# Hybrid streaming encoder on 8 cores: the relative table, W_out's rows, two branch projections and TensorE's idle matmuls moved

## The chip, the cores and the metric

One Trainium2 chip; the program runs on its 8 cores, each with two of the sixteen 128-row blocks of the sequence. The metric is device time in microseconds of the slowest core, the median of several runs.

## What is computed

One layer, x (2048 x 1024), all in float32 accuracy (the kernel splits each operand into a high and a low float16 half and makes three products, high by high, high by low, low by high):

```python
h = rms_norm(x, g_pre)
z = h @ w_in + b_in        # qa ka va ga | qf kf vf gf fz | ma mb
ya = swa_sink_attention(qa, ka, va, sinks, rel_bias) * silu(ga)   # window of 2 chunks, T5 bias
yb = forgetting_attention(qf, kf, vf, log_sigmoid(fz)) * silu(gf) # causal, all earlier frames
merged = sigmoid(ma) * (ya @ w_branch_a) + sigmoid(mb) * (yb @ w_branch_b)
out = x + rms_norm(merged @ w_out, g_post)
```

## The kernel before

Each core needs the keys and values of branch B of the whole sequence, but queries, gates and results of its own 256 rows only. x comes in pieces of one or two tiles (pieces 0 and 1 are the core's own), weights in panels of 128 columns, staged in float32 and split: the high half by ScalarE or GpSimd, the low half by VectorE or GpSimd (`low_part`, L1269; GpSimd L949 to L961).

The order of all work is one list, `Schedule.steps`, made by hand. Every engine's program walks the same list and takes what is its own: `split` (both halves of a panel; SyncE uses the same step to issue the load of the panel `WST` = 3 further on, in `load_w`, behind a wait for the low half of the panel whose place it takes), `job` (a projection on TensorE: 24 matmuls for 8 blocks of the sum and 3 products), `first` (the part of a job that can run before its last input is there), `pass` (one of the five parts of the first values job), `evac` (results out of PSUM). `late_lo` names panels whose low half VectorE makes at a `lo` step instead of at the `split`.

At the start TensorE runs `keep_busy` (matmuls of `ones` into bank 7, L1504) twice, 8 and 6 of them; float32 matmuls leave two records each. Then come the values jobs of the core's own tiles (`first_pass`, L1617), the sum of squares of piece 2 (L1543), the step `rel`, and the four keys jobs of the own tiles (L1619). In `rel` TensorE multiplies the bias table by a one-hot matrix (L1737), ScalarE copies the row (L1055) and SyncE stores it. The table's DMA is the last of the initial group in SyncE's program (L834). After that the dense part runs: values and keys of all other tiles (L1585, L1592), then the attention of eight heads with the gate and merge-gate projections between, to about 342 us.

The end has eight channel blocks d. For each: job `br d` (24 matmuls of 256 columns, both branches, L1560), VectorE's products with the gates (L1254), their sum (L1259), ScalarE's high half (L1124), VectorE's low half (L1261), and `out d`, 12 matmuls of 512 columns with W_out's row block d (L1719). The split of `br d+3` stands behind `br d`, that of W_out row d+2 too. W_out's rows have a stage of their own of `WST_OUT` = 4 places over the queries' memory: rows 0 and 1 are loaded behind the last `bias`, rows 2 and 3 in the split steps of rows 0 and 1:

```python
elif st[0] == "split" and st[1][0] == "wout":
    if st[1][1] < WST_OUT // 2:
        load_w_out(st[1][1] + WST_OUT // 2)
    if st[1][1] == WST_OUT // 2:
        sp.dma_start(x_nat...); sp.dma_start(g_row...)
    load_w_out(st[1][1] + WST_OUT)
```

Around the last y (step `y`, VectorE; `y_hi`, ScalarE; `y_lo`, VectorE L1465) TensorE runs the last two merge-gate jobs and three quarters of `br 0`. Last come squares, root, gain and the sum with x, and four stores.

Of the kernel before, what the change touches and what calls it, by code (L numbers as in the profile page):

```python
# [36 lines left out]
KT = D // P  # L37
# [103 lines left out]
WST_OUT = 4  # L141
# [17 lines left out]
class Schedule:  # L159


    def __init__(self):
        self.steps, self.jobs, self.panels, self.turns = [], [], [], []
        self.ring = {}
        add = self.steps.append
# [71 lines left out]
        for _ in range(3):  # L237
            add(("pass", ("v", 0, 0)))
        add(("columns", 1))
        add(("lo", ("v", 1)))  # L240
        split(("v", 2))
        job(("ss", 1))
# [60 lines left out]
        for step in range(H + 1 + max(behind for _, behind, _ in ORDER)):  # L303
            for kind, behind, g in ORDER:
# [3 lines left out]
                if kind in ("first", "job", "evac", "split"):  # L308
                    if g < FILL[h]:
                        j = own[own.index(("gate", 1, 0)) + FILL_FIRST + FILL_EARLY + sum(FILL[:h]) + g]  # L310
                        if kind == "first":
                            add(("first", j))
                        elif kind == "job":
                            self.jobs.append(todo.pop(0))
                            add(("job", j))
                        elif kind == "evac":
                            add(("evac", j))
                        else:
                            if j[0] == "gate":
                                add(("gated", j))  # L320
                            split_ahead()
                elif kind in ("YT", "y", "y_hi", "y_lo"):

                    if h == H - 1:

                        if kind == "YT":
                            add(("evac", last[0]))
                            split_ahead()
                            add(("job", last[1]))
                            self.jobs.append(todo.pop(0))  # L330
                            add(("first", last[2]))
                        elif kind == "y":
                            self.jobs.append(todo.pop(0))
                            add(("job", last[2]))
                            add(("first", ("br", 0)))
                    if h % 2:
                        (turn if kind == "YT" else add)((kind, h // 2))
                    if h == H - 1:
                        if kind == "y_hi":
                            add(("evac", last[1]))  # L340
                        elif kind == "y_lo":
                            split_ahead()
                            add(("evac", last[2]))
                            split_ahead()
                elif kind == "T":
                    if (h, g) == (H - 1, 3):
                        last = todo[0:3]
                        self.jobs.append(todo.pop(0))
                        add(("job", last[0]))
                    turn((kind, h, g))  # L350
                else:
                    if (kind, h, g) == ("PV", H - 1, SWA):
                        add(("first", last[1]))
                    add((kind, h, g))
                    if (kind, h, g) == ("bias", 0, 1):
                        split_ahead()

                    if kind == "S" and h == 0 and g in range(1, 2 * FILL_EARLY, 2):
                        self.jobs.append(todo.pop(0))
                        add(("job", self.jobs[-1]))  # L360
                    elif kind == "max" and h == 0:
                        for j in self.jobs[-FILL_EARLY:]:
                            add(("evac", j))
                            add(("gated", j))
                            split_ahead()
# [54 lines left out]
def build(nc, x_tiles, x_natural, x_own, w_v, w_p, data_c, shape_c, rel_c, offsets, g_post, out):  # L420
# [131 lines left out]
    with ExitStack() as ctx:  # L552
# [8 lines left out]
        rel_loaded = sem("rel_loaded")  # L561
# [212 lines left out]
        def _(sp):  # L774
# [47 lines left out]
            load_w(1)  # L822
            load_x(1)
            sp.dma_start(offs[:, :], offsets).then_inc(offsets_loaded, 16)
            load_w(2)
            load_w(3)
            load_w(4)
# [3 lines left out]
            load_x(2)  # L831
            load_w(6)
            load_w(7)
            sp.dma_start(rel[:, :], rel_c).then_inc(rel_loaded, 16)  # L834
            with nc.allow_non_contiguous_dma(reason="rows of the band"):
                for st in plan.steps:
                    if st[0] == "rel":
# [3 lines left out]
                        sp.dma_start(e_dram.rearrange("(h q) -> h q", h=H)[:, 0:REP * NREL].rearrange("h (r n) -> h r n", n=NREL),  # L841
                                     eb[:, :].unsqueeze(1).to_broadcast([H, REP, NREL])).then_inc(eb_stored, 16)
                    elif st[0] == "split" and st[1][0] == "wout":
                        if st[1][1] < WST_OUT // 2:
                            load_w_out(st[1][1] + WST_OUT // 2)
                        if st[1][1] == WST_OUT // 2:
                            sp.dma_start(x_nat[:, :, :], x_own.rearrange("(t p) d -> p t d", p=P)).then_inc(tail_loaded, 16)
                            sp.dma_start(g_row[:, :], g_post).then_inc(tail_loaded, 16)
                        load_w_out(st[1][1] + WST_OUT)
                    elif st[0] == "split" and plan.stage_no[st[1]] + WST >= 8:  # L850
                        load_w(plan.stage_no[st[1]] + WST)
                    elif st[0] == "hilo" and 4 <= st[1] + 2 < len(PIECES):
                        load_x(st[1] + 2)
# [645 lines left out]
        def _(pe):  # L1499
# [225 lines left out]
            off = {}  # L1725
            for st in plan.steps:
                if st == ("norm", 0):
                    keep_busy(6)
                if st[0] == "pass":
                    first_pass(st[1], False)  # L1730
                elif st == ("norm", 1):
# [152 lines left out]
```

## Time and profile before

| | us |
|---|---|
| median of 3 runs (396.82 to 397.26) | 397.15 |
| the profiled execution's own time | 395.93 |
| its span, slowest core (7) | 394.2 |
| spans of the eight cores | 389.7 to 394.2 |
| TensorE busy, core 7 | 374.1 (95%) |
| VectorE, ScalarE, GpSimd busy | 260.9, 209.2, 90.6 |

The profile is that of core 7. A line of the timeline joins equal instructions that follow one another; a matmul's end is modelled, so starts are the safer reading. PEld is the load of weights into TensorE, SPq SyncE's issue of a DMA. "Idle before" names the engine or DMA whose event ended the wait.

### The profile page before, as it was taken

Reading aid. Unit: us, or ns where it says so; the run is one execution under the profiler, and the core shown is the slowest. Engines: PE = TensorE matmul, PEld = TensorE weight load, DVE = VectorE, ACT = ScalarE, POOL = GpSimd, SP = SyncE. Lnnn points to the kernel's source line nnn. Section 1 sums busy time; section 2 is a strip of 40 time slices with the busy share of each in tenths; the row PEclk is TensorE's granted clock in tenths of the full one; section 3 lists DMA queues with packets and bytes.
Section 4 is the critical chain, followed back from the end, with each engine's and each line's share of the span. In section 5 each row is a group of like instructions: output and inputs, shape, how many; then the busy total and the mean of one; then the engine's idle time right before and its main releaser. Section 6 shows DMA issues by size and latency. Waiting matters only on the chain.

```text
span 394.2 us, 8302 instructions; the slowest of 8 cores (389.7 to 394.2 us)
## 1 busy us (share of the span) xinstructions
PE 374.1 (95%) x3169; PEld 290.5 (74%) x3169; DVE 260.9 (66%) x662; ACT 209.2 (53%) x445; POOL 90.6 (23%) x100
## 2 busy tenths in 40 slices
PE   6779999999999999999999999999999999998994
PEld 6666888556886468864688888889888988865651
DVE  4944876337453645453327569998899996777775
ACT  4564673725553353523335446766677757544623
POOL 1379200400431130402020035321231313000000
PEclk9896999999999999999999999999999999999998
DMA  7998666151246031110230456675565526179402
GB/s 210 323 334 278 190 250 226 53 214 53 103 166 231 37 106 55 56 53 2 44 39 28 141 153 228 221 218 164 192 204 167 172 67 255 56 210 304 180 2 106
DMA packets 18208, 60.04 MB, mean 152 GB/s; under 512 B 2010, under 2 KB 3578, under 8 KB 18170
## 3 DMA queue, kind: packets, MB, share of 16 engines
q1 hardware_dynamic: 18170, 59.51, 46.3%
q8 instruction: 26, 0.43, 0.4%
q14 instruction: 12, 0.10, 0.1%
HBM read 58.23 MB, written 1.28 MB: 151 GB/s over the span
## 4 chain that ended last, share of the span: by engine, by line
PE 68%; DVE 15%; DMA 6%; issue 4%; ACT 3%; SPq 3%; DVEq 0%; ACTq 0%
PE bank L1592 36%; PE bank L1585 19%; DMA rel<-rel 5%; PE bank L1619 3%; DVE probs_t L1433 3%; PE bank L1704 3%; PE bank L1656 2%; DMA w_out_stage<-w_p 2%; DVE w_ring L1269 2%; DVE scores_odd L1397 1%; SPq L803 1%; ACT w_ring L1090 1%; DVE branch_products L1254 1%; DVE w_out L1269 1%; PE bank L1681 1%
## 5 line engine op out<-in xcount | busy, mean ns | idle before, releaser
L1585 PE MATMUL bank<-wv,h_chunks 128*128 128x260 f16 x672 | 76.6, 274 | 0.0
L1592 PE MATMUL bank<-h_own,w_ring 128*128 128x256 f16 (+1 forms) x648 | 76.6, 275 | 0.0
L1592 PE MATMUL bank<-h_chunks,wk 128*128 128x512 f16 (+1 forms) x384 | 74.1, 352 | 0.0
L1585 PEld LDWEIGHTS bank<-wv,h_chunks 128*128 128x128 f16 x672 | 65.7, 98 | 9.7
L1592 PEld LDWEIGHTS bank<-h_own,w_ring 128*128 128x128 f16 x648 | 62.5, 98 | 9.3
L1592 PEld LDWEIGHTS bank<-h_chunks,wk 128*128 128x128 f16 x384 | 37.5, 98 | 33.9
L1211 DVE SCALAR_TENSOR_TENSOR keys<-bank,bias,keys 64x512 f16<-64x512 f32 (+1 forms) x40 | 25.7, 643 | 46.9 <-ACT keys L1019 46.4
L1019 ACT ACTIVATE keys<-bank,bias 64x512 f16<-64x512 f32 (+1 forms) x40 | 23.9, 597 | 51.0 <-PE bank L1592 45.9
L1269 DVE SCALAR_TENSOR_TENSOR w_ring<-w_stage,w_ring 128x1024 f16<-128x1024 f32 x34 | 41.7, 1225 | 5.2 <-ACT w_ring L1090 4.3
L1153 ACT ACTIVATE probs_t<-bank 128x512 f16<-128x512 f32 x40 | 23.6, 590 | 25.2 <-PE bank L1704 25.2
L1433 DVE SCALAR_TENSOR_TENSOR probs_t<-bank,probs_t 128x512 f16<-128x512 f32 x40 | 26.9, 682 | 3.6 <-ACT probs_t L1153 3.6
L1012 ACT ACTIVATE values<-bank 128x256 f16<-128x256 f32 x32 | 12.2, 380 | 31.0 <-PE bank L1585 30.9
L928 POOL TENSOR_TENSOR h_chunks<-x_stage,h_chunks 128x2048 f16<-128x2048 f32 x5 | 20.4, 4075 | 33.8 <-ACT h_chunks L1110 33.8
L1199 DVE SCALAR_TENSOR_TENSOR forget_z<-bank,data 128x4 f32<-128x4 f32 x32 | 5.2, 163 | 30.9 <-ACT values L1012 30.5
L1327 DVE SCALAR_TENSOR_TENSOR x_stage<-x_stage,data,bank 128x256 f32<-128x256 f32 (+1 forms) x64 | 24.6, 456 | 0.1
L1719 PE MATMUL bank<-w_out,merged 128*128 128x512 f16 x96 | 21.9, 379 | 2.6 <-DVE merged L1261 2.5
L949 POOL TENSOR_SCALAR w_ring<-w_stage 128x1024 f16<-128x1024 f32 x15 | 17.8, 1185 | 25.4 <-DMA w_stage<-w_p 14.9
L937 POOL COPY q<-q 64x256 f16<-64x256 f16 x16 | 6.3, 395 | 69.7 <-ACT q L1026 42.2
L1656 PE MATMUL bank<-keys,q 128*128 128x128 f16 (+3 forms) x112 | 21.4, 295 | 0.0
L1090 ACT ACTIVATE w_ring<-w_stage 128x1024 f16<-128x1024 f32 x19 | 20.0, 1052 | 0.3
L1719 PEld LDWEIGHTS bank<-w_out,merged 128*128 128x128 f16 x96 | 9.1, 98 | 13.4 <-issue 3.9
L1560 PE MATMUL bank<-y_t,w_ring 128*128 128x256 f16 x144 | 16.5, 272 | 0.9 <-DVE w_ring L1269 0.9
(182 smaller groups left out, 637.7 us busy)
## 6 DMA issues: line engine op xcount, KB each, us to landing
w_stage<-w_p SPq DMA_DIRECT2D x44, 512.0 KB, 4.8
x_stage<-x_tiles SPq DMA_DIRECT2D x16, 512.0 KB, 6.3
c_row<-forget_c SPq DMA_DIRECT2D x8, 576.0 KB, 5.0
x_rows_early<-x_natural SPq DMA_DIRECT2D x8, 512.0 KB, 8.1
w_out_stage<-w_p SPq DMA_DIRECT2D x8, 512.0 KB, 8.2
x_rows<-x_natural SPq DMA_DIRECT2D x7, 512.0 KB, 8.8
c_row<-forget_c SPq DMA_DIRECT2D x8, 448.0 KB, 4.6
w_stage_early<-w_v SPq DMA_DIRECT2D x2, 520.0 KB, 8.5
```

The costliest lines, as they stand in the source:

```text
L928: pool.tensor_tensor(by_tile(h_of(c, 1), cols), x_piece(p), by_tile(h_of(c, 0), cols), ALU.subtract).then_inc(h_lo, 1)
L1019: ins = act.activation(k_st[rows, 2 * i + odd, cols], src[rows, 0:cols.stop - cols.start], ACT.Identity, bias=bias(b32, "kf", i, rows))
L1090: act.activation(w_parts(panel)[0], w_in_stage(panel), ACT.Copy, scale=SC_W).then_inc(w_hi, 1)
L1153: act.activation(pt[:, v % RING, 0, 0:n], tp[t % 2][:, 0:n], ACT.Copy, scale=SC_P).then_inc(pt_hi, 1)
L1211: ins = dve.scalar_tensor_tensor(out=k_st[other, 2 * i + odd, cols], in0=src[rows, 0:cols.stop - cols.start], scalar=bias(b32, "kf", i, ro ...
L1269: dve.scalar_tensor_tensor(out=w_parts(panel)[1], in0=w_in_stage(panel), scalar=SC_W, in1=w_parts(panel)[0], op0=ALU.mult, op1=ALU.subtrac ...
L1327: dve.scalar_tensor_tensor(out=x_k, in0=x_k, scalar=data[:, D_G + k:D_G + k + 1], in1=inverse, op0=ALU.mult, op1=ALU.mult).then_inc(normed ...
L1433: dve.scalar_tensor_tensor(out=pt[:, v % RING, 1, 0:n], in0=tp[t % 2][:, 0:n], scalar=SC_P, in1=pt[:, v % RING, 0, 0:n], op0=ALU.mult, op1 ...
L1585: ins = pe.matmul(dst[:, 0:2 * VP], h_of(c, a)[:, k, t * P:(t + 1) * P], wv16[:, b, k, 2 * g * VP:2 * (g + 1) * VP], **flags)
L1592: ins = pe.matmul(dst[:, 0:n_cols], w[a][:, k, :], h_of(c, b)[:, k, 0:n_cols], **flags)
L1656: ins = pe.matmul(to, q16[:, 1, part, h, cols], k_st[:, h, s0 * P:(s0 + b - a) * P], start=part == 0, stop=part == 1 and not mask)
L1719: ins = pe.matmul(out_bank[t][half][:, :], m16[:, a, k, t * P:(t + 1) * P], w_out16[:, k, b, half * D // 2:(half + 1) * D // 2], start=k = ...
```

## The change

The table's DMA is issued right behind the offsets. In the list, the fourth pass of the first values job goes ahead of the second column sums; `br 1` is split together with `br 0`, its low half made behind `y_hi`, and three quarters of job `br 1` follow those of `br 0`. Loads of W_out rows 2 and 3 move into the split step of `br 0`; x_own and g_post are issued behind the load of row 7. `keep_busy(6)` becomes 10, then a wait for the normed first tile, then 3 more. No line of GpSimd's program is touched.

```diff
--- before.py
+++ after.py
@@ -237,6 +237,7 @@
         for _ in range(3):
             add(("pass", ("v", 0, 0)))
         add(("columns", 1))
+        add(("pass", ("v", 0, 0)))
         add(("lo", ("v", 1)))
         split(("v", 2))
         job(("ss", 1))
@@ -326,6 +327,8 @@
                         if kind == "YT":
                             add(("evac", last[0]))
                             split_ahead()
+                            self.late_lo.append(("br", 1))
+                            split_ahead()
                             add(("job", last[1]))
                             self.jobs.append(todo.pop(0))
                             add(("first", last[2]))
@@ -337,9 +340,10 @@
                         (turn if kind == "YT" else add)((kind, h // 2))
                     if h == H - 1:
                         if kind == "y_hi":
+                            add(("first", ("br", 1)))
+                            add(("lo", ("br", 1)))
                             add(("evac", last[1]))
                         elif kind == "y_lo":
-                            split_ahead()
                             add(("evac", last[2]))
                             split_ahead()
                 elif kind == "T":
@@ -822,6 +826,7 @@
             load_w(1)
             load_x(1)
             sp.dma_start(offs[:, :], offsets).then_inc(offsets_loaded, 16)
+            sp.dma_start(rel[:, :], rel_c).then_inc(rel_loaded, 16)
             load_w(2)
             load_w(3)
             load_w(4)
@@ -831,7 +836,6 @@
             load_x(2)
             load_w(6)
             load_w(7)
-            sp.dma_start(rel[:, :], rel_c).then_inc(rel_loaded, 16)
             with nc.allow_non_contiguous_dma(reason="rows of the band"):
                 for st in plan.steps:
                     if st[0] == "rel":
@@ -841,13 +845,14 @@
                         sp.dma_start(e_dram.rearrange("(h q) -> h q", h=H)[:, 0:REP * NREL].rearrange("h (r n) -> h r n", n=NREL),
                                      eb[:, :].unsqueeze(1).to_broadcast([H, REP, NREL])).then_inc(eb_stored, 16)
                     elif st[0] == "split" and st[1][0] == "wout":
-                        if st[1][1] < WST_OUT // 2:
-                            load_w_out(st[1][1] + WST_OUT // 2)
-                        if st[1][1] == WST_OUT // 2:
+                        load_w_out(st[1][1] + WST_OUT)
+                        if st[1][1] == KT - 1 - WST_OUT:
                             sp.dma_start(x_nat[:, :, :], x_own.rearrange("(t p) d -> p t d", p=P)).then_inc(tail_loaded, 16)
                             sp.dma_start(g_row[:, :], g_post).then_inc(tail_loaded, 16)
-                        load_w_out(st[1][1] + WST_OUT)
                     elif st[0] == "split" and plan.stage_no[st[1]] + WST >= 8:
+                        if st[1] == ("br", 0):
+                            for k in range(WST_OUT // 2, WST_OUT):
+                                load_w_out(k)
                         load_w(plan.stage_no[st[1]] + WST)
                     elif st[0] == "hilo" and 4 <= st[1] + 2 < len(PIECES):
                         load_x(st[1] + 2)
@@ -1725,7 +1730,9 @@
             off = {}
             for st in plan.steps:
                 if st == ("norm", 0):
-                    keep_busy(6)
+                    keep_busy(10)
+                    pe.wait_ge(normed_h, KT)
+                    keep_busy(3)
                 if st[0] == "pass":
                     first_pass(st[1], False)
                 elif st == ("norm", 1):
```

## Rows read from the trace of the kernel before

**Rows 1.** The page: granted clock in 40 slices; chain that ended last, share by line

```profile
PEclk9896999999999999999999999999999999999998
...
PE bank L1592 36%; PE bank L1585 19%; DMA rel<-rel 5%; PE bank L1619 3%; DVE probs_t L1433 3%; PE bank L1704 3%; PE bank L1656 2%; DMA w_out_stage<-w_p 2%; DVE w_ring L1269 2%; DVE scores_odd L1397 1%; SPq L803 1%; ACT w_ring L1090 1%; DVE branch_products L1254 1%; DVE w_out L1269 1%; PE bank L1681 1%
```

**Rows 2.** The list of cores: span and mean granted clock

```profile
core 0: 391.9 us, clock 0.989
...
core 7: 394.2 us, clock 0.983
```

**Rows 3.** Timeline, core 7, TensorE: start, duration, what, [idle before <- releaser]

```profile
10.87 0.63 PE L1617 MATMUL bank<-wv,h_own 128*128 128x130 f16 x8 [2.71 <-ACT h_own L1096]
...
20.30 6.39 PE L1617 MATMUL bank<-wv,h_own 128*128 128x260 f16 x64 [1.04 <-ACT h_own L1096]
26.75 0.67 PE L1543 MATMUL bank<-diagonal,ones 128*128 128x256 f32 x2
29.35 1.23 PE L1737 MATMUL bank<-rel 32*8 32x320 f32 x2 [1.93 <-DMA rel<-rel]
30.51 13.36 PE L1619 MATMUL bank<-h_own,wk 128*128 128x256 f16 x96
43.70 0.50 PE L1585 MATMUL bank<-wv,h_chunks 128*128 128x260 f16 x3
```

**Rows 4.** Timeline, core 7, SyncE's queue at the start

```profile
11.16 0.64 SPq L834 DMA_DIRECT2D rel<-rel  x1
```

**Rows 5.** Timeline, core 0, TensorE, 20 to 44

```profile
27.48 0.60 PE L1543 MATMUL bank<-diagonal,ones 128*128 128x256 f32 x2
29.67 0.70 PE L1737 MATMUL bank<-rel 32*8 32x320 f32 x2 [1.59 <-DMA rel<-rel]
30.30 10.65 PE L1619 MATMUL bank<-h_own,wk 128*128 128x256 f16 x96
40.80 2.82 PE L1585 MATMUL bank<-wv,h_chunks 128*128 128x260 f16 x24
```

**Rows 6.** Stretches, core 7; the third number from the right is the granted clock

```profile
30.00:32.00 2.00, 2.00 (x10) 1.03 (x9) 2.00 (x7) 0.62 (x2) 1.97 (x1) 0.50 1.02 360
36.00:38.00 2.00, 2.00 (x20) 1.77 (x18) 0.97 (x2) 1.96 (x3) 1.89 (x3) 0.98 0.69 172
```

**Rows 7.** Timeline, core 7, VectorE from 342 on: `y_lo`, low halves of `br`

```profile
343.37 0.69 DVE L1465 TENSOR_TENSOR y_t<-y_gated,y_t 128x512 f16<-128x512 f32 x1 [0.70 <-ACT y_t L1165]
...
344.67 2.54 DVE L1269 SCALAR_TENSOR_TENSOR w_ring<-w_stage,w_ring 128x1024 f16<-128x1024 f32 x2 [0.62 <-ACT w_ring L1090]
```

**Rows 8.** Timeline, core 7, SyncE, TensorE and ScalarE, 347 to 359

```profile
347.61 2.30 SPq L810 DMA_DIRECT2D w_out_stage<-w_p  x4
...
354.24 2.78 PE L1560 MATMUL bank<-y_t,w_ring 128*128 128x256 f16 x24
...
354.47 1.06 ACT L1090 ACTIVATE w_out<-w_out_stage 128x1024 f16<-128x1024 f32 x1 [2.47 <-DMA w_out_stage<-w_p]
...
358.96 2.75 PE L1719 MATMUL bank<-w_out,merged 128*128 128x512 f16 x12 [1.94 <-DVE merged L1261]
```

**Rows 9.** Timeline, core 0, TensorE's `out 1`

```profile
356.55 2.75 PE L1719 MATMUL bank<-w_out,merged 128*128 128x512 f16 x12 [1.73 <-DVE merged L1261]
```

**Rows 10.** Timeline, core 7: piece 2 and the last key low half

```profile
29.53 3.21 DVE L1327 SCALAR_TENSOR_TENSOR x_stage<-x_stage,data,bank 128x256 f32<-128x256 f32 x8
...
33.26 2.12 POOL L961 TENSOR_TENSOR wk<-w_stage,wk 128x1024 f16<-128x1024 f32 x1
...
36.82 1.91 ACT L1110 ACTIVATE h_chunks<-x_stage 128x2048 f16<-128x2048 f32 x1
...
38.77 2.29 DVE L1341 TENSOR_TENSOR h_chunks<-x_stage,h_chunks 128x2048 f16<-128x2048 f32 x1 [0.95 <-ACT h_chunks L1110]
```

**Rows 11.** Stretches, core 7; second number from the right is the DMA engines' share

```profile
334.00:342.00 8.00, 7.74 (x92) 7.06 (x90) 5.73 (x15) 3.41 (x6) 0.95 (x2) 1.00 0.12 47
```

**Rows 12.** DMA issues: count, KB each, us from issue to landing

```profile
g_post<-g_post SPq DMA_DIRECT2D x1, 512.0 KB, 13.7
```

## The prediction

> **What bounds the kernel now.** I first read the chain of waits [rows 1]: most of it is TensorE on its own projections, with one foreign piece, the DMA of the table `rel`, at 5%, and a smaller one, the W_out stage. The clock line beside it (a digit for each 9.86 us) is full nearly everywhere, with an 8 in the second slice and a 6 in the fourth. The list of cores [rows 2] says how far each core can fall before another one is the slowest: core 7 ends at 394.2, core 0 at 391.9. The time is that of the last core, so I make the sum for both. (The six others, done in the same way, come out between them or below.)
>
> At the start the reader is to see in TensorE's timeline [rows 3] a queue that has finished the sums of squares of piece 2 at 27.42 (26.75 + 0.67) and then stands until 29.35 for `rel`, whose DMA was issued at 11.16 [rows 4], behind all loads of the start. The keys block (96 matmuls) starts at 30.51 and takes 13.2 us to the next job at 43.70. On core 0 [rows 5] the same block takes 10.5 (30.30 to 40.80). The stretches [rows 6] tell the difference: on core 7 the granted clock is 0.50, the lower level (1.2 GHz), at 30 to 32 and back at 0.98 only by 36 to 38.
>
> From 43.70 to 342 TensorE is nearly always busy, and all that it waits for there moves with it. So a microsecond saved before it should arrive at 342.
>
> At the end [rows 7, 8], W_out's third row is late: its load is issued only with the group at 347.61, because SyncE first waits for the splits of three branch panels; ScalarE stands 2.47 us for it at 354.47, VectorE's low half comes behind that, the merged values of channel block 1 behind that, and TensorE starts `out 1` at 358.96 where it had finished `br 3` at 356.86 (354.24 + 2.62, 24 matmuls at the 0.109 us that the keys block has on core 0): a hole of 2.10, reported as 1.94. On core 0 the report is 1.73 [rows 9], so with the same 0.16 the hole is 1.89.
>
> **The change, part by part.** *The table sooner.* Its issue moves from behind 8 staged weight panels to just behind the offsets, at about 4.2 us; all later initial issues move back by its 0.64 us [rows 4]. Its 32 x 328 numbers are under a tenth of a panel of 512 KB, so the loads behind it lose little but that. How long it takes from issue to landing is bounded by its present 18.1 (29.3 - 11.2), for in the changed kernel fewer loads stand ahead of it: landed by 22.3 at the latest, ahead of 27.42. So `rel` costs TensorE only its two matmuls, 0.63 as on core 0 [rows 5], and the keys block begins at 27.42 + 0.63 = 28.05 on core 7, at 28.08 + 0.63 = 28.71 on core 0: 2.46 and 1.59 us sooner.
>
> *What is late next.* The last low half of the key weights is there at 35.38 (33.26 + 2.12) [rows 10]; the fourth job wants it in its last third, at 28.05 + 7.9 + 1.75 = 37.7. VectorE's norm of piece 2 ends at 32.74, then come ScalarE's 1.91 and VectorE's 2.29 [rows 10]: 36.9, wanted at 28.05 + 10.5 = 38.55. Both fit, with 1.6 to 2.3 us to spare; behind that no transfer is tight.
>
> *The clock.* The low stretch began right behind the hole before `rel`, which is gone. I take the block at full clock, 10.5 us: the next job starts at 38.55 on core 7, 5.15 sooner, and at 39.21 on core 0, 1.59 sooner. Bounds: nothing of the 2.7 us returns, or all of it.
>
> *21 unread matmuls (14 before) and a pass moved.* Seven more fill the hole that ends at 10.87 [rows 3]: four behind the first six, three behind the norm (done by about 9.7, so they end by 10.5 at the higher level). They read `ones` and write a bank nobody reads, and nothing waits for them except what stands behind them, which waits for ScalarE until 10.87: cost 0, at the lower level some tenths, which the range holds. The fourth pass of the first values job (8 matmuls of 130 columns) moves ahead of the second column sums: 0.45 us at the higher level, 0.9 at the lower. Between the sums and what reads them VectorE has the low half of panel 1 in its queue (1.2 us, as the others of its kind [rows 7]), so at the higher level the pass costs nothing and at the lower up to 0.9; from below, a low stretch before 16 that disappears gives core 0 up to 0.7 back. I take 0, between the two.
>
> *W_out rows in pairs.* Loads 2 and 3 are issued in the step of `br 0`'s split, behind the last merge-gate split, at about 333 instead of 347.6. Core 7's DMA engines are 0.12 busy from 334 to 342 [rows 11], so the megabyte is there by 341 even at the 6.9 us that the late one took (354.47 - 347.61). It stands ahead of `br 3` in SyncE's queue, which waits until 341.3 anyway. The hole of 2.10 (core 0: 1.89) goes. x_own and g_post move behind load 7, to about 359. With g_post's 13.7 us [rows 12] they land near 374; their first reader comes after the last output matmul, later than 380 (at 356.1 there are still 28 us of TensorE work). Cost 0, with 7 us of cover.
>
> *Two projections ahead.* ScalarE's high half of `br 1` falls into its idle time before the last y (cost 0). VectorE's low half, 1.27, now stands ahead of `y_lo`, which waited 0.70 for ScalarE [rows 7]: `y_lo` is 0.5 late, but one low half is gone from behind it. Four low halves of some 1.2 from 344.67 on [rows 7] ended at 349.5 ahead of the first merge; now three, started 0.4 later, at 345.1: 348.8. That is 0.7 sooner, and TensorE, which has three quarters of `br 0` and `br 1` to do meanwhile, loses nothing. After that VectorE's chain (two low halves 2.45, the products, the merged sum and its low half) is no longer than TensorE's 5.2 a block (36 matmuls), so 2.10 + 0.7 = 2.8 on core 7 and 1.89 + 0.7 = 2.6 on core 0 reach the end.
>
> *GpSimd.* No line of its program is in the diff; I cost that part of the description at nothing.
>
> **Sum.** Core 7: 394.2 - 5.15 - 2.8 = 386.2. Core 0: 391.9 - 1.6 - 2.6 = 387.7, now the last. The span falls by 6.5, and the profiled time of 395.93 to 389.4. The three plain runs have a median of 397.15, 1.2 above that execution, so the forecast is 390.6.
>
> **Rivals.**
> *The clock falls at the keys all the same.* For: core 0 had such a hole (1.59) and kept the full clock [rows 5], so the hole alone does not decide. Against: after the change there is hardly a hole between 20.3 and 28 (20.30 + 6.39 = 26.69, and 26.75). Core 7 then keeps the 2.7 us loss and 0.5 on `rel`: 386.2 + 3.2 = 389.4, time 392.3. Chance 0.15.
> *It falls elsewhere.* The moved pass no longer fills the pause behind the second sums: over 1 us there and 1.04 before 20.3 [rows 3]. A low stretch in the 64 matmuls from 20.3 costs the last core what the one at 30 cost, 1.5 to 2.7: 392.1 to 393.3. Chance 0.11. The Trainium skill (TensorE: Matmul & The Clock Gate, "What's actually happening") says that the gate's look at the activity is not tied to the kernel's start, so which matmuls run low shifts from run to run; by it, one of eight cores may be hit in any run. The trace agrees: the eight cores differ.
> *The table lands no sooner*, because transfers of one queue share the engines and not the order. Then only the tail is gained: 397.15 - 2.6 = 394.5. Chance 0.03, and 0.01 that the tail's gain is missing too, no change.
> *W_out still late*, by contention with `br 2`, or `first br 1` holding `br 0` back behind a late panel: the tail's 2.7 are missing, 393.3. Chance 0.06.
> *Slower than before.* The pauses between 15 and 20.3 let the clock fall before the values block and it stays low through it and the keys: 6.4 + 10.5 = 16.9 us more, counted from the new start. Core 7 would start its next job at 38.55 + 16.9 = 55.4, 11.7 later than now, less 2.8: 406. Since a low stretch costs half its length and the last core has 6.5 in hand, it turns slower than before from a low stretch of 13 us on; the longest seen lasts from some 30 to 36 [rows 6]. Chance 0.04.
>
> **Numbers.** Forecast 0.60, its own range 389.2 to 391.8 (core 0 with 0.7 back and without the 1.2 between plain and profiled runs at one end, the pass at the lower level at the other). Low end of the whole: 388.7. High end 393.0, which takes in the first rival and most of the second. Faster by over 0.2% (about what a measurement of this kernel can tell from no change) 0.95, within it 0.01, slower 0.04.
>
> **What would show it.** TensorE's first `rel` matmul right behind the sums of piece 2, at about 27.4, and a keys block of 10.5 us at clock 1.0 on all cores: right. A wait for ScalarE or VectorE's `h_chunks` before the first values job behind the keys (38.6): cover too thin. ScalarE's third W_out high half with no wait for a DMA, and `out 1` directly behind `br 3`: right. `y_lo` more than 1 us later, or a wait for `g_post`: the tail's account is wrong. The forecast fails if the last core is one whose clock fell where it did not before.

## The result, and the profile after

The changed kernel takes 388.09 us (median of 4 runs, 387.77 to 388.31), the kernel before beside it 397.2 (396.82 to 398.77). The ratio is 0.9763 [0.9735, 0.979]: 9.1 us faster. The sum had a fall of 6.5, to 390.6; the result lies 0.6 below the low end of the range (388.7). Direction and places were right, the size was too small.

The page and the list of cores of the changed kernel, against [rows 1, 2]. The page is that of the slowest core, which is now core 2. Most line numbers are 5 higher than before (L1597 is L1592, L1724 is L1719), that of `rel` 7 (L1744 is L1737), those of SyncE's loads 4 (L807 is L803).

```profile
PEclk9999999999999999999999999999999999999999
...
PE bank L1597 36%; PE bank L1590 19%; DMA w_stage<-w_p 5%; DVE probs_t L1438 3%; PE bank L1709 3%; PE bank L1661 2%; DVE w_out L1274 2%; DVE w_ring L1274 2%; ACT w_ring L1095 2%; DVE scores_odd L1402 2%; DVE branch_products L1259 1%; PE bank L1686 1%; DVE w_spare L1274 1%; PE bank L1594 1%; SPq L807 1%
```

```profile
core 0: 386.0 us, clock 0.998
...
core 2: 386.6 us, clock 0.998
...
core 7: 384.7 us, clock 0.999
```

The `rel` DMA and the W_out stage have gone from the chain; the load of a weight panel, `w_stage`, has taken the place of `rel` with the same 5%. The 8 and the 6 have gone from the clock line. Core 7, the last one before, is now the first, and the eight cores lie within 1.9 us instead of 4.5. Timeline of core 7, TensorE and SyncE's issue of `rel`, against [rows 3, 4]:

```profile
4.08 0.32 SPq L829 DMA_DIRECT2D rel<-rel  x1
...
16.68 2.42 PE L1622 MATMUL bank<-wv,h_own 128*128 128x130 f16 x32 [1.45 <-DVE wv L1274]
19.86 6.39 PE L1622 MATMUL bank<-wv,h_own 128*128 128x260 f16 x64 [0.76 <-ACT h_own L1101]
26.09 0.67 PE L1548 MATMUL bank<-diagonal,ones 128*128 128x256 f32 x2
26.69 0.70 PE L1744 MATMUL bank<-rel 32*8 32x320 f32 x2
27.32 10.65 PE L1624 MATMUL bank<-h_own,wk 128*128 128x256 f16 x96
37.81 2.82 PE L1590 MATMUL bank<-wv,h_chunks 128*128 128x260 f16 x24
```

Core 0, TensorE, against [rows 5]:

```profile
20.32 6.39 PE L1622 MATMUL bank<-wv,h_own 128*128 128x260 f16 x64 [0.93 <-ACT h_own L1101]
...
27.07 0.70 PE L1744 MATMUL bank<-rel 32*8 32x320 f32 x2
27.70 10.65 PE L1624 MATMUL bank<-h_own,wk 128*128 128x256 f16 x96
38.19 2.82 PE L1590 MATMUL bank<-wv,h_chunks 128*128 128x260 f16 x24
```

`rel` waits for nothing, and the keys block takes 10.49 on both cores (on all eight). On core 0 the block of 64 values matmuls ahead of it is 0.94 sooner too. This is the same block in the kernel before, and the stretch 14 to 16 of core 0, first before and then after:

```profile
21.26 6.39 PE L1617 MATMUL bank<-wv,h_own 128*128 128x260 f16 x64 [0.87 <-issue]
...
14.00:16.00 2.00, 2.00 (x11) 1.73 (x10) 2.00 (x4) 1.07 (x1) 0.00 (x0) 0.50 0.97 331
```

```profile
14.00:16.00 2.00, 1.03 (x10) 0.84 (x8) 2.00 (x4) 1.24 (x2) 0.00 (x0) 1.00 1.00 316
```

The stretches of core 7 show the clock that stood at 0.50 in [rows 6]:

```profile
30.00:32.00 2.00, 2.00 (x21) 1.79 (x19) 1.97 (x6) 0.98 (x3) 2.00 (x2) 1.00 0.98 350
```

The end on core 7, against [rows 7, 8]: SyncE's second pair of W_out rows, VectorE's `y_lo`, TensorE's `out 0`, `br 3` and `out 1`, then the DMA of g_post against [rows 12].

```profile
326.58 0.90 SPq L814 DMA_DIRECT2D w_out_stage<-w_p  x2
...
337.56 0.68 DVE L1470 TENSOR_TENSOR y_t<-y_gated,y_t 128x512 f16<-128x512 f32 x1
...
344.54 2.75 PE L1724 MATMUL bank<-w_out,merged 128*128 128x512 f16 x12 [0.18 <-DVE merged L1266]
...
347.13 2.78 PE L1565 MATMUL bank<-y_t,w_ring 128*128 128x256 f16 x24
...
349.75 2.75 PE L1724 MATMUL bank<-w_out,merged 128*128 128x512 f16 x12
```

```profile
g_post<-g_post SPq DMA_DIRECT2D x1, 512.0 KB, 8.9
```

`out 1` starts 2.62 behind the start of `br 3`, so directly behind its end. g_post, issued at 353.06, lands by 362.0, and nothing waits for it. One wait is new: TensorE's sum of squares of piece 3 waits for `diagonal`, which VectorE makes from that piece's reciprocal roots. This is core 2, ScalarE, VectorE and TensorE:

```profile
27.77 1.06 ACT L1095 ACTIVATE wk<-w_stage 128x1024 f16<-128x1024 f32 x1 [2.46 <-DMA w_stage<-w_p]
...
29.54 3.21 DVE L1332 SCALAR_TENSOR_TENSOR x_stage<-x_stage,data,bank 128x256 f32<-128x256 f32 x8
...
39.98 1.23 DVE L1274 SCALAR_TENSOR_TENSOR w_ring<-w_stage,w_ring 128x1024 f16<-128x1024 f32 x1
...
41.13 0.15 DVE L1301 RECIPROCAL rms<-rms 128x2 f32<-128x2 f32 x1
...
41.32 0.48 DVE L1308 TENSOR_SCALAR diagonal<-ident,rms 128x128 f32<-128x128 f32 x2
...
41.95 0.67 PE L1548 MATMUL bank<-diagonal,ones 128*128 128x256 f32 x2 [1.00 <-DVE diagonal L1308]
```

The chain that ended last leads through this wait. It starts with the load of the third key panel, which lands at 27.75 and for which ScalarE waits 2.46; behind it ScalarE copies the values that VectorE waits for, and so VectorE's norm of piece 2 starts at 29.54 (1.77 behind the start of ScalarE's high half, as on all eight cores before; 27.76 and 29.53 on core 7). So by this chain, with the table's wait gone, the load of this panel is what TensorE comes to wait for next, through ScalarE and VectorE; no run moves that load.

Stretch by stretch, as a mean over the eight cores of each profiled execution (differences of the starts in the timelines):

| us | keys start | keys block | to br 0 | br 0 to out 0 | out 0 to the end | span |
|---|---|---|---|---|---|---|
| before | 30.04 | 11.70 | 298.81 | 9.15 | 42.31 | 392.01 |
| after | 27.68 | 10.49 | 298.92 | 8.21 | 40.33 | 385.62 |

That is 2.36 + 1.21 + 0.94 + 1.98 = 6.49, less 0.11 in the middle: 6.4 us. The time fell by 9.1. The experiments were to find the rest.

(In some executions a few cores are held at a granted clock of 0.81: where this lasts for a large part of the run, the execution is left out of every time below, and such cores are left out of the means over a profile's cores; in `proj_only` four cores are held so from about 360 on, and its times are upper bounds.)

### The profile page after: what moved, and what is told of

Read it like the earlier page. It is cut to its first block, busy times and chain, and to the rows that moved or that the text cites. A ratio compares the mean times of both kernels' runs of the same rounds, so it can differ in the third digit from the quotient of the medians.

```text
span 386.6 us, 8330 instructions; the slowest of 8 cores (384.7 to 386.6 us)
## 1 busy us (share of the span) xinstructions
PE 370.8 (96%) x3183; PEld 290.3 (75%) x3183; DVE 260.8 (67%) x662; ACT 209.0 (54%) x445; POOL 86.8 (22%) x100
## 4 chain that ended last, share of the span: by engine, by line
PE 65%; DVE 18%; ACT 5%; issue 5%; DMA 5%; SPq 2%; DVEq 0%; ACTq 0%
PE bank L1597 36%; PE bank L1590 19%; DMA w_stage<-w_p 5%; DVE probs_t L1438 3%; PE bank L1709 3%; PE bank L1661 2%; DVE w_out L1274 2%; DVE w_ring L1274 2%; ACT w_ring L1095 2%; DVE scores_odd L1402 2%; DVE branch_products L1259 1%; PE bank L1686 1%; DVE w_spare L1274 1%; PE bank L1594 1%; SPq L807 1%
## 5 line engine op out<-in xcount | busy, mean ns | idle before, releaser
L1597 PE MATMUL bank<-h_own,w_ring 128*128 128x256 f16 (+1 forms) x648 | 76.6, 275 | 0.0
L1597 PE MATMUL bank<-h_chunks,wk 128*128 128x512 f16 (+1 forms) x384 | 74.1, 352 | 0.0
L1597 PEld LDWEIGHTS bank<-h_own,w_ring 128*128 128x128 f16 x648 | 62.6, 98 | 9.3
L1597 PEld LDWEIGHTS bank<-h_chunks,wk 128*128 128x128 f16 x384 | 37.5, 98 | 33.9
L1724 PE MATMUL bank<-w_out,merged 128*128 128x512 f16 x96 | 21.9, 379 | 0.5 <-DVE merged L1266 0.5
L1686 PE MATMUL bank<-values,probs_t 128*128 128x128 f16 x136 | 16.9, 220 | 0.8 <-DVE probs_t L1438 0.8
L1724 PEld LDWEIGHTS bank<-w_out,merged 128*128 128x128 f16 x96 | 9.2, 98 | 11.0 <-issue 1.2
```

Source lines behind the costliest of these rows:

```text
L1597: ins = pe.matmul(dst[:, 0:n_cols], w[a][:, k, :], h_of(c, b)[:, k, 0:n_cols], **flags)
L1686: pe.matmul(acc_bank[h % 2][:, out_at], pt[:, v % RING, 0, r * P:(r + 1) * P], vals.rearrange("p a n -> p (a n)"), start=first, stop=False)
L1724: ins = pe.matmul(out_bank[t][half][:, :], m16[:, a, k, t * P:(t + 1) * P], w_out16[:, k, b, half * D // 2:(half + 1) * D // 2], start=k = ...
```

## The experiments

Two quantities are followed beside the time. The *mean span* is over all cores of a kernel's runs; the *last core* is the mean, over runs, of the longest span. The metric is the last core: in every run of every kernel here the time is that core's span plus 1.67 to 1.81.

| kernel | runs | mean span | last core | median time | ratio |
|---|---|---|---|---|---|
| before, beside the first four | 21 | 393.36 | 396.34 | 398.14 | |
| before_again | 9 | 393.35 | 395.88 | 397.40 | 0.999 [0.9965, 1.0015] |
| rel_only | 6 | 390.51 | 392.65 | 394.24 | 0.9922 [0.9897, 0.9946] |
| busy_only | 9 | 393.61 | 396.77 | 398.47 | 1.0007 [0.9983, 1.003] |
| tail_only | 6 | 389.29 | 391.23 | 392.69 | 0.9886 [0.9852, 0.9921] |
| before, beside the next four | 11 | 392.20 | 395.67 | 397.86 | |
| wout_only | 5 | 389.39 | 391.16 | 392.38 | 0.989 [0.9837, 0.9943] |
| proj_only | 10 | 390.52 | 393.67 | 395.56 | 0.9945 [0.9911, 0.9979] |
| no_pass | 3 | 385.55 | 386.63 | 388.46 | 0.9767 [0.9705, 0.9829] |
| no_busy_pass | 4 | 385.65 | 386.73 | 388.14 | 0.9759 [0.9709, 0.9808] |
| before, beside the last four | 7 | 392.73 | 395.76 | 397.64 | |
| fill_both | 4 | 390.70 | 392.75 | 394.70 | 0.9919 [0.9894, 0.9944] |
| busy_tail | 3 | 388.72 | 391.57 | 393.50 | 0.989 [0.9863, 0.9918] |
| after_again | 2 | 385.69 | 386.25 | 387.95 | |
| split_later | 2 | 385.17 | 387.00 | 388.76 | |
| after | 4 | 385.63 | 386.32 | 388.09 | 0.9763 [0.9735, 0.979] |

### The kernel before, once more

No edit.

> The kernel before, unchanged, for the spans of all cores in every execution. Theory A (what lies between the profiled 395.93 and the plain median 397.15 is the lower clock level, which falls on other cores and for longer in some executions): the time stands 1.7 us over the longest span in every execution, the longest span moves between some 394 and 397, and in each execution the core with the longest span is among those with the lowest mean clock. Theory B (a plain execution carries 1.2 us more around its span): the longest spans stay near 394.2 and the time stands 2.9 over them.

Theory A holds. The time is 1.67 to 1.81 over the longest span throughout, and in 45 of all 48 runs of the kernel before, beside this batch and the later ones, the last core is among the three with the lowest mean clock. Beside the first four kernels, 21 runs of before have a last core of 394.2 to 397.7. The profiled execution of the forecast, whose last core is 394.2, is as low as the lowest of them. This repeat also showed something that the first profile did not, a fall of the clock near 360. Core 0 of it, TensorE around `out 1`, and the stretch 362 to 364:

```profile
354.97 2.78 PE L1560 MATMUL bank<-y_t,w_ring 128*128 128x256 f16 x24
360.48 4.44 PE L1719 MATMUL bank<-w_out,merged 128*128 128x512 f16 x12 [2.72 <-DVE merged L1261]
```

```profile
362.00:364.00 2.00, 2.00 (x7) 0.60 (x6) 1.97 (x5) 0.00 (x0) 0.00 (x0) 0.50 0.96 279
```

The 12 matmuls take 4.44 instead of 2.75, behind a wait of 2.72 instead of the 1.94 of [rows 8]. This core ran 396.7.

### The table alone

```diff
             sp.dma_start(offs[:, :], offsets).then_inc(offsets_loaded, 16)
+            sp.dma_start(rel[:, :], rel_c).then_inc(rel_loaded, 16)
...
-            sp.dma_start(rel[:, :], rel_c).then_inc(rel_loaded, 16)
```

> Before, with the table's DMA behind the offsets and nothing else. Theory A (the hole before the table's matmul makes the clock fall at the keys): the keys block takes 10.5 us at the full level on all cores and starts 1.6 to 2.5 sooner; spans 388 to 390.3, time 392.0. Theory B (the thirteen unread matmuls hold the clock there): the hole is gone and the keys block still runs at 1.2 GHz in part on several cores, 12 to 13 us; time 394 to 395. In both the values jobs at 12 to 16 us still show the lower level.

Mean span 2.85 below before, ratio 0.9922. All cores start the keys block without a wait for `rel`, and none falls at 30: the mechanism of theory A. Its time was missed: 394.24 instead of 392.0, a number that lay in the range of theory B. The last core still stands 2.1 above the mean; in the profile, cores 3 and 4 lose the clock in `out 1`, and both end at about 392.5. Core 3 shows what the forecast had named as a too thin cover, VectorE's `h_chunks` 0.77 late behind a keys block at full clock:

```profile
28.30 10.65 PE L1619 MATMUL bank<-h_own,wk 128*128 128x256 f16 x96
39.72 2.82 PE L1585 MATMUL bank<-wv,h_chunks 128*128 128x260 f16 x24 [0.77 <-DVE h_chunks L1341]
```

### The unread matmuls and the moved pass alone

```diff
         add(("columns", 1))
+        add(("pass", ("v", 0, 0)))
...
-                    keep_busy(6)
+                    keep_busy(10)
+                    pe.wait_ge(normed_h, KT)
+                    keep_busy(3)
```

> Before, with the unread matmuls (4 + 3 with their wait, instead of none) and the moved pass, and nothing else. Theory A: the hole of some 2 us before the table stays, the clock falls at the keys on most cores as before, and the time is 396.0 to 397.2. Theory B: the hole stays but no core's clock falls, all keys blocks take 10.5 and the time is about 393.5.

No difference in time (1.0007). The clock between 10 and 18 is full on 7 of 8 cores, where in the profile of before it fell on 7 of 8, and at 30 it falls on 7 of 8 all the same (6 of 8 in the profile of before). Core 7, timeline and stretch 30 to 32:

```profile
29.13 1.21 PE L1740 MATMUL bank<-rel 32*8 32x320 f32 x2 [2.33 <-DMA rel<-rel]
30.27 13.45 PE L1620 MATMUL bank<-h_own,wk 128*128 128x256 f16 x96
```

```profile
30.00:32.00 2.00, 2.00 (x10) 1.25 (x10) 2.00 (x7) 0.43 (x1) 2.00 (x2) 0.50 1.01 334
```

So the early busy time does not protect the keys block; the hole ahead of it matters.

### The end alone, and its two halves

`tail_only` has the diff's edits around `br 1` and all of W_out's. `wout_only` has the second kind alone:

```diff
-                        if st[1][1] < WST_OUT // 2:
-                            load_w_out(st[1][1] + WST_OUT // 2)
-                        if st[1][1] == WST_OUT // 2:
+                        load_w_out(st[1][1] + WST_OUT)
+                        if st[1][1] == KT - 1 - WST_OUT:
...
+                        if st[1] == ("br", 0):
+                            for k in range(WST_OUT // 2, WST_OUT):
+                                load_w_out(k)
```

`proj_only` has the first kind alone:

```diff
+                            self.late_lo.append(("br", 1))
+                            split_ahead()
...
+                            add(("first", ("br", 1)))
+                            add(("lo", ("br", 1)))
...
-                            split_ahead()
```

> Before, with both edits of the end (W_out rows 2 and 3 loaded in the split of br 0; br 1 split and begun ahead of the last y). The forecast's sum: 2.6 to 2.8 us sooner, 394.5. What the trace of the changed kernel points to: 3.3 (0.95 at out 0 instead of 0.7, 2.10 at the W_out wait, 0.3 at the very last wait), 393.9.

> Before, with the loads of W_out rows 2 and 3 in the split of br 0 and nothing else. The hole at out 1 (1.3 to 2.1 us) goes on all cores, and with it the fall of the clock behind it, which some cores show at 356 to 362 in the runs so far (2 us each): mean core span 2.3 to 2.6 below before's 393.4, time 3 below before. If the fall there has another cause, cores with the lower level at 350 to 362 remain and the mean falls by 1.9 only.

> Before, with br 1 split and begun ahead of the last y and nothing else. The three low halves end 0.7 to 0.95 sooner, and the late W_out load, whose issue stands behind them, is as much sooner: out 0 0.95 sooner, the hole at out 1 as long as before, so 0.7 to 0.95 on the mean core span; time 397.4 beside a before of 398.2. Rival: the hole takes the gain back, out 1 starts no sooner, no change.

| us, mean of the cores | br 0 to out 0 | out 0 to the end | waits at out 1 |
|---|---|---|---|
| before (profiled) | 9.15 | 42.31 | 0.95 to 1.94 |
| before_again | 9.16 | 43.00 | 1.13 to 2.72 |
| wout_only | 9.15 | 40.25 | none |
| proj_only | 8.21 | 42.02 | none (2 cores), 1.68 to 2.59 (6) |
| tail_only | 8.21 | 40.31 | none |

`proj_only` leaves W_out's row 2 where it was, and on six of its eight cores it is too late for `out 1`; core 2, TensorE:

```profile
351.68 2.78 PE L1563 MATMUL bank<-y_t,w_ring 128*128 128x256 f16 x24
357.06 4.44 PE L1722 MATMUL bank<-w_out,merged 128*128 128x512 f16 x12 [2.59 <-DVE merged L1264]
```

Where `out 1` waited for nothing, none of 66 cores of the profiles has a stretch at the lower level at 350 to 368; where it waited, 8 of 30 have one. So late rows cost 2.0 (42.31 - 40.33) where no clock falls, and 2.7 to 2.9 in the mean of executions with falls (43.00 and, in `rel_only` and `busy_only`, 43.2).

The stages came as expected, but all three kernels gained more than that: by their ratios `tail_only` 4.5 us where 2.6 to 3.3 were expected, `wout_only` 4.4 instead of 3, `proj_only` 2.2 instead of 0.7 to 0.95. In the mean span it is 4.1, 2.8 and 1.7; the rest is the last core, which stands 1.9 and 1.8 above the mean in the first two, 3.0 and 3.5 in the before beside them. In `proj_only` the two cores without a wait at `out 1` explain a part; the rest stays open.

### The changed kernel without the pass, and without pass and unread matmuls

`no_pass` is the changed kernel with the fourth pass back in its old place; `no_busy_pass` has `keep_busy(6)` back too.

> The changed kernel with its unread matmuls but the fourth pass back behind the second column sums. Theory A (the unread matmuls hold the clock, the pass does nothing): no lower level at 12 to 16, time 387.8 to 388.3. Theory B (the pass matters, because it takes 0.45 us of TensorE work out of the pause behind the sums or puts it into the one before): the level falls at 14 to 20 on some cores, time over 388.7.

> The changed kernel without the seven unread matmuls and without the moved pass (6 unread ones and the old order at the start). The forecast counted both at nothing: then 388.1, the changed kernel's time. Theory A now: the hole of 2.2 to 3.7 us before the first values job makes the clock fall at 12 to 16 on most cores, as it did in the run with the table alone; that makes the values block at 20 start later on cores where the fall lasts, mean core span 386.0 to 386.6 instead of 385.6, the last core at 387.5 to 388.5, time 389.2 to 390.2.

Both have the mean span of the changed kernel (385.55 and 385.65 beside 385.63) and its median within 0.4. So the seven matmuls and the pass are worth nothing that the time of so few runs shows. The expected 386.0 to 386.6 was missed: the clock fell at 12 to 16 on 3 of 8 cores of `no_busy_pass` and not on most (on 1 of 8 in `no_pass`, where none was expected). Where it falls there, the keys do come later: over the six profiles in which TensorE does not wait for `rel`, the 15 cores with such a fall start the keys block at 28.37 in the mean, the 33 others at 27.79, 0.57 later with a standard error of 0.18. Once it was more: core 7 of `no_busy_pass` ran 388.3, with a wait of 1.87 for the piece-2 `diagonal` and low stretches at 12 to 14 and 28 to 32 (its seven others ran 383.9 to 386.8):

```profile
27.77 0.67 PE L1547 MATMUL bank<-diagonal,ones 128*128 128x256 f32 x2 [1.87 <-DVE diagonal L1307]
28.37 1.18 PE L1741 MATMUL bank<-rel 32*8 32x320 f32 x2
29.47 11.81 PE L1623 MATMUL bank<-h_own,wk 128*128 128x256 f16 x96
```

That one execution does not show how often this comes.

### The holes filled, the data as late as before

This separates a hole in TensorE's work from the lateness of what it waits for: the kernel before, with unread matmuls in both holes.

```diff
                 elif st[0] == "rel":
+                    for _ in range(9):
+                        pe.matmul(sc[0][:, 0:P], ones[:, :], ones[:, :], start=True, stop=True)
                     pe.wait_ge(rel_loaded, 16)
...
                 elif st[0] == "out":
+                    if st[1] == 1:
+                        for _ in range(9):
+                            pe.matmul(job_bank(("br", 4))[:, 0:P], ones[:, :], ones[:, :], start=True, stop=True)
```

> The kernel before, with nothing moved, but nine unread matmuls of ones ahead of TensorE's wait for the table, and nine more behind br 3, ahead of out 1 (about 2.2 us each time at the higher level). Both waits stay as late as they are: the table and W_out's row 2 still come late. Theory A (the holes themselves let the clock fall, and the falls are what scatters the cores and lifts the last one): the keys block takes 10.5 us on all cores or all but one although it still starts at about 30, no core has a stretch at the lower level at 350 to 365, the gap from br 0 to out 0 stays 9.15; the mean core span falls by 1.0 to 2.0, the last core stands 1.0 to 2.0 above the mean instead of 2.5 to 3.3 (the stretch at 12 to 16 still has its falls), and the median time falls by 2.0 to 3.5 us (ratio 0.991 to 0.995). Theory B (the clock falls by a cause of its own, at these moments whatever TensorE does): 5 or more of 8 cores still have a keys block over 11, and the ratio is 1.000 or a little above, since the filling can only delay.

Core 7, TensorE, at the table, at `out 1`, and the stretch 30 to 32:

```profile
27.63 2.17 PE L1737 MATMUL bank<-ones 128*128 128x128 f32 x18
29.73 0.70 PE L1739 MATMUL bank<-rel 32*8 32x320 f32 x2
30.36 10.65 PE L1619 MATMUL bank<-h_own,wk 128*128 128x256 f16 x96
40.86 2.82 PE L1585 MATMUL bank<-wv,h_chunks 128*128 128x260 f16 x24
...
352.18 2.78 PE L1560 MATMUL bank<-y_t,w_ring 128*128 128x256 f16 x24
354.80 2.17 PE L1760 MATMUL bank<-ones 128*128 128x128 f32 x18
358.02 2.75 PE L1719 MATMUL bank<-w_out,merged 128*128 128x512 f16 x12 [1.05 <-DVE merged L1261]
```

```profile
30.00:32.00 2.00, 2.00 (x17) 1.48 (x16) 2.00 (x6) 0.47 (x2) 1.94 (x1) 1.00 1.02 336
```

The keys block still starts late (mean 29.88) and `out 1` too, but the block takes 10.49 or 10.50 on all eight cores and none falls near 360. The mean span is 2.0 below before, the last core 3.0, the ratio 0.9919. So theory A holds: the idle time costs clock on top of its own length, and 3 of the 9 us come back without one byte arriving sooner. The last core stands 2.05 above the mean, just over the 1.0 to 2.0 expected; the falls at 10 to 18, on 4 of 8 cores here, are left.

### The changed kernel without the table's edit

`busy_tail` is the changed kernel with the table's DMA back at the end of the initial group.

> The changed kernel with the table's load back at its old place: unread matmuls, moved pass, W_out rows and br 1 as changed. Theory A (time is the last core's span, the gains add in the mean, and each removed fall also takes scatter away): keys start 30.5, block 11.6 to 12.1 (low stretch at 30 on most cores), br 0 to out 0 8.21, no fall at 360; mean core span 389.0 to 389.5 like the kernel with the end alone changed, last core 1.5 to 2.2 above the mean, ratio 0.987 to 0.991; so the table is worth 1.2 to 1.4% in the changed kernel, more than the 0.8% that it gave alone. Theory B (the three parts are plain sums on every core): the table alone gave 0.78% and so this kernel stands at 0.976 + 0.008 = 0.984.

Ratio 0.989, not the 0.984 of plain sums: in the changed kernel the table is worth 1.3%, alone 0.8%. The mean goes from 388.72 to 385.63, 3.1 less (alone 2.85), but the last core from 391.57 to 386.32, 5.2 less (alone 3.7). The last core stands 2.85 above the mean here, more than the 1.5 to 2.2 expected, with three runs only. Beside the two runs of `after_again` on the same chip the differences are 3.0 and 5.3.

### One more step moved, and the changed kernel again

In `split_later` the panel split behind the third keys job is split behind the fourth, so that `root 3` stands ahead of its halves; some steps of the list change places, no work is left out.

```diff
             job_and_stage(("k", 0, j))
-            if j == 2:
+            if j == 3:
                 split_ahead()
```

> The changed kernel, with one more step moved: the weight panel that is split behind the third keys job is split behind the fourth, so that root 3 stands ahead of its high half on ScalarE and of its low half on VectorE. In the changed kernel the sum of squares of piece 3 waits 0.2 to 1.0 us for VectorE's diagonal at 42 on 7 cores. Expected: that wait is gone on all cores, the mean core span falls by 0.3 to 0.7, and the median by the same, to 387.4 to 387.8 beside 388.1 of the changed kernel (ratio to the kernel before 0.974 to 0.976). Rival: piece 3 has slack behind it and the wait comes back at the next reader of h_chunks or of the later panel: no change.

> The changed kernel once more, beside the others of this batch on the same chip: ratio 0.974 to 0.979 of the kernel before; mean core span 385.6, last core 0.5 to 1.0 above it; no fall of the clock between 10 and 384 on any core; the wait for diagonal at 42 again 0.2 to 1.0 us on most cores.

In `after_again` the spans came out as expected, with two misses: cores 2 and 5 have a low stretch at 12 to 16, and the wait at 42 is absent on four. In `split_later` the wait is gone on all eight cores, core 2 for one:

```profile
41.01 0.60 PE L1548 MATMUL bank<-diagonal,ones 128*128 128x256 f32 x2
```

The mean span over the cores of all its executions, without those at 0.81, is 385.05 (34 cores of seven) beside 385.74 (36 cores of six) for `after_again`: 0.69 less, with 0.16 as the standard error of the difference, and 0.3 to 0.7 expected. The time remains unclear, with two runs of 387.28 and 390.24 where 387.4 to 387.8 were expected. In the second, core 0 waited at an earlier place and lost the clock, at 1.2 GHz in the stretch 30 to 32:

```profile
27.61 0.67 PE L1548 MATMUL bank<-diagonal,ones 128*128 128x256 f32 x2 [1.62 <-DVE diagonal L1308]
```

```profile
30.00:32.00 2.00, 2.00 (x11) 1.40 (x10) 2.00 (x6) 0.72 (x2) 1.92 (x2) 0.50 1.02 358
```

This kernel has the lower mean; whether it beats the changed one in the metric stays open.

## Why the prediction was wrong in size

**The step that failed** is the last one of the sum: "The three plain runs have a median of 397.15, 1.2 above that execution, so the forecast is 390.6." The 1.2 was treated as something that every execution carries. The time stands 1.67 to 1.81 over the last span in every run, and 1.73 (395.93 - 394.2) in the profiled one, so nothing of that kind exists. The 1.2 was the draw: which cores lose the clock changes from execution to execution, the metric takes the maximum of eight, and the profiled one had a low maximum. A change that takes the falls away takes most of the scatter away with them: filling two holes alone took the height of the last core over the mean from 3.0 to 2.05. It was 2.5 to 3.5 before, and is 0.7 after. This is where the expected 6.5 became 9.1: about 7 in the mean (392.2 to 393.4 down to 385.63), and 1.8 to 2.8 in that height. Without the 1.2, the same sum would have said 389.4, still 1.3 too high.

**That 1.3** is the span: 387.7 forecast for the last core, 386.3 measured. Core 0, on which it rested, ended at 386.0, and the 1.7 that were missing lie at two places. It started its keys block at 27.70 instead of 28.71. The forecast had named what may have done that, a low stretch before 16 that disappears and gives up to 0.7 back, and had taken 0: core 0 had the lower level from 12 to 18 before and the full clock after, and its values block came 0.94 sooner. And the tail gave 3.20 on core 0 (0.94 + 2.26) instead of 2.6 (2.92 in the mean of the cores): the first merge came 0.94 sooner, not 0.7. Nor was the right core seen: core 2, the first before at 389.7, is the last after at 386.6, and core 7 went from the last to the first. The starts of single cores in one execution differ from those in the next by a microsecond, and a sum for two of them can't say which will be the last. (The low end 389.2 of the forecast's own range does not follow either: with the 0.7 and without the 1.2 the sum gives 388.7.)

**Term by term.** *The table*: right; the first `rel` matmul at 26.7 on core 7, no wait, the DMA landed 8.4 behind its issue (at most 18.1 in the forecast). *The clock at the keys*: right, 10.49 on all cores; the rival that it falls there anyway did not come. *What is late next*: the three covers held in the changed kernel, but "behind that no transfer is tight" was wrong: the key panel's load holds VectorE's norm of piece 2 where it was, and what VectorE does behind it, a low half ahead of the reciprocal last, lets TensorE wait 0.2 to 1.0 for `diagonal` at 42 on seven of eight cores. Core 3 of `rel_only`, where that load let ScalarE wait 3.82, shows that the cover of `h_chunks` is thin. *The unread matmuls and the pass*: no cost, right; but they keep the clock up at 12 to 16 (42 of 60 cores fall there without both edits, 5 of 40 with them), and where no table holds TensorE, the cores without such a fall start their keys 0.57 sooner in the mean, which the forecast offered core 0 and then took as 0. *W_out*: right in the hole (1.98 in the mean beside 2.10 and 1.89). But a second cost was missing: the clock that a quarter of the waiting cores lose behind it, 1.7 us in `out 1` (4.44 - 2.75). The trace of before did not show one, and I took that for its absence. *Two projections*: right in kind. `y_lo` waited for nobody, nor did TensorE for it. *x_own and g_post*: cost 0, right; g_post was issued 6 sooner than forecast, as all of the end, and landed 8.9 instead of 13.7 behind its issue, at 362 instead of 374. *GpSimd*: nothing to be seen.

**The rivals.** The fall elsewhere did not come in the profiled execution: every core has full clock from 10 to 380; in the second profile of the changed kernel it came on two cores at 12 to 16, too early to hit the dense part, and they ended at 384.7 and 385.8. The table did land sooner, W_out was not late, and no core turned slower. The Trainium skill (TensorE: Matmul & The Clock Gate, "What's actually happening"), by which the fall may shift from run to run, is borne out by the kernel before (falls on cores 0 and 4 near 360 in one execution, on none in another). I used that rule for a risk of the changed kernel and not where it mattered more, for the spread of the kernel before.

## What to carry to other kernels

A time that is the maximum over cores has a height over the mean. Before the sum, look at the spans of many executions of the kernel before, not of the profiled one; if a change removes what scatters them, as here, the gain in the maximum is that in the mean plus most of that height. And an idle hole of TensorE has two prices, its length and the clock behind it: fill it with unread matmuls to measure the second alone, which takes a few lines, even where the data can't come sooner.

## What the runs showed of the hardware

Short holes cost the clock, often but not always. Over the profiled executions with a wait for `rel` of 1.36 to 3.4 us, the keys block took over 11 us on 42 of 54 cores; where there was no such wait (or, with filling, at most 0.5), on 3 of 54, one of them at full clock with a wait in front of its end, the two others behind a wait of 1.87 and of 1.62 ahead of the piece-2 sums. In front of `out 1`, waits of 2.13 to 3.4 had a fall behind them on 8 cores, waits of 0.95 to 2.44 had none on 22. The ranges overlap, so the length of the wait alone does not decide, and it is not the same at the two places. That a filled hole has no fall behind it, on 8 of 8 cores at both, is shown; why waits for `rel` of up to 2.53 (core 1 of `before_again`) had none, on 12 of the 54 cores, is open.

The waits themselves also scatter: with the end of the kernel unchanged, W_out's row 2 let `out 1` wait 0.95 to 3.4 us.
